# A two-stage decoder kernel: first stage in another order, values of tiles 5 to 7 behind the first gathers, ten small loads in one

## The chip, the cores and the metric

The kernel runs on all 8 NeuronCores of one Trainium2 chip, with no traffic between them. The metric is the device time of the slowest core in microseconds; the executions shown are of the kernel before.

## The reference, cut to what matters

The model is one layer of a decoder trunk on 1024 tokens of width 1024. Only what the kernel's stages mirror is kept here.

```python
z = rmsnorm(x) @ w_in            # q, k, v and the inputs of two convolutions
a = diff_attention(q, k, v, lam) # 4 heads, q and k RMS-normed, causal
u = silu(group_layernorm(causal_depthwise_conv(cf_a * sigmoid(cf_gate), 31 taps)))
c = sc_b * causal_depthwise_conv(sc_c * sc_x, 3 taps)
x = x + concat(a, u, c) @ w_out
# PEER, per token: 8 heads, 16 of 16384 experts each
s_top, i_top = top_k(query @ keys, 16)        # twice per head
sel_s, sel_i = top_k(sums of both, 16)
ue, ve = u_tab[eid], v_tab[eid]               # 128 rows of 2 x 1024 per token
x = x + (softmax(sel_s) * gelu(ue . h)) @ ve
```

## The kernel before, in words

Each core owns 128 tokens, as two pieces of 64 (one from the front of the sequence, one from its end), and works out keys and values of all 1024 tokens itself, in 8 tiles of 128. A tile's keys are 8 steps ("key", n, k) of three 128x512 matmuls each (`project`, line 692: upper and lower parts of x and the weight), its values 8 steps ("value", n, k) in the same way. `key_sums`, `key_norm` and `turn_k` norm a key tile and transpose it: ACT squares, DVE sums, POOL takes the inverse root (`group_norm`, line 609), DVE scales, TensorE transposes (line 680), ACT copies out. `split_x` makes the two parts of a token tile on ACT (line 849) and DVE (line 1156).

The order is written out by hand. `prologue()` returns one list of steps; each engine walks the same list and does its own part of each step (`run`), waiting by semaphores. So an engine meets its instructions in list order, and what stands behind a waiting one waits too. SyncE (SP) has an order of its own, in the function under `@block.sync`: 53 rows of loads and waits. The prologue takes in keys and values, the query projection, both convolutions (the 31 taps of `taps`, line 1052, on DVE), attention of piece 0 (`attention_steps`), the output projection `w_out` (line 749), the second norm (`norm2`, which reads `gain2`), and query, match and choose of the first pair of PEER heads (`query_steps`; `queries` is line 769, `match` line 781, `choose` lines 1189 to 1231). `ROOM` says how many key or value steps are put behind which step of attention.

Then come 128 slots. Each slot is one gather on POOL (line 604) of 128 rows of 8 KB, a dot product on DVE (line 1237), a weighting on ACT (lines 958 to 963) and two 128x512 matmuls that add it up (`expert_sum`, line 797); `slot_steps()` spreads the other head pairs and the whole mixer of piece 1 over the slots. A gather writes into one of 10 buffers: buffers 8 and 9 lie over the convolution weights, four over the upper and lower weights of keys, four over those of values. So gathers 2 to 5 wait for the last key matmul, gathers 6 to 9 for the last value matmul, and gather g from 10 on for the sum of slot g-8. On POOL gathers 0 to 5 stand in the list at the last step of choose, gathers 6 to 9 at the start of the slots. `seed` (line 790) starts the sums.

SP's loads by their lines in the profile: 465 (token tiles), 475 (query weights), 492 to 495 (ten small loads), 500 (convolution weights), 511 (the PEER keys), 521 (w_out), 530 (gain2).

Of the kernel before, what the change touches and what calls it, by code (L numbers as in the profile page):

```python
# [67 lines left out]
AHEAD = [4, 5, 6, 7]  # L68
# [3 lines left out]
DMA_SCRATCH = 1024  # L72

# [36 lines left out]
ROOM = {"scores": 2, "turn_probs": 1, "norm2": 9, "copy_h2": 2, "copy_query": 2}  # L110


def prologue():

    def tile(n, *between):

        steps = kv_steps(n)
        return steps[:KT] + [("turn_k", n - 1)] * (n in (1, 3)) + steps[KT:KT + 2] + list(between) + steps[KT + 2:]

    first = kv_steps(0)  # L120
    steps = [("split_x", 0)] + [("split_w", 0, k) for k in range(KT)] + [("token_rms", 0)]
    steps += first[:KT] + [("split_w", 1, k) for k in range(4)] + [("key_sums", 0)] + [("split_w", 1, k) for k in range(4, KT)]
    steps += [("key_norm", 0), ("split_x", 1)] + first[KT + 2:]
    steps += kv_steps(1)[:KT // 2] + [("own",), ("constants",)] + tile(1, ("token_rms", 1))[KT // 2:]
    steps += [("conv_in", 0), ("split_x", 2), ("conv_in", 1), ("glu",), ("conv_in", 2), ("turn_k", 1), ("conv_in", 3), ("conv_in", 4),
              ("split_x", 3), ("q",)]
    steps += kv_steps(2)[:KT] + [("turn_q",), ("short",)] + kv_steps(2)[KT:] + [("ln_mean",), ("token_rms", 2), ("split_x", 4)]
    steps += tile(3, ("ln_var",), ("token_rms", 3))

    ahead = [step for n in AHEAD for step in kv_steps(n)]  # L130
    turns, splits = [], []

    def turn_keys(wait):
        while turns and len(steps) >= turns[0][1] * wait:
            steps.append(("turn_k", turns.pop(0)[0]))

    def split_tokens():
        while splits and len(steps) >= splits[0][1]:
            steps.append(("split_x", splits.pop(0)[0]))

    def fill(room):

        while room and ahead:
            step = ahead.pop(0)
            split_tokens()
            steps.append(step)
            room -= 1
            while ahead and ahead[0][0] not in ("key", "value"):
                step = ahead.pop(0)
                if step[0] == "key_sums":  # L150
                    turn_keys(0)
                    turns.append((step[1], len(steps) + (10 if step[1] == AHEAD[0] else 13)))
                steps.append(step)
                if step == ("value_out", AHEAD[0]):
                    splits.append((AHEAD[2], len(steps) + 9))

    fill(4)
    steps += [("turn_k", 3)]
    fill(4)
    steps += [("split_x", 5)]  # L160
    for step in attention_steps(0) + query_steps(0, 0):
        if step[0] == "combine_norm":
            turn_keys(0)
        steps.append(step)
        fill(ROOM.get(step[0], 0))
        turn_keys(1)
        split_tokens()
        if step == ("w_out", 0, KT - 1):
            steps.append(("split_x", TT - 1))
        if step[0] == "choose":  # L170
            if step[-1] == 0:

                turn_keys(0)
                steps += [x for x in ahead if x[:2] == ("key", AHEAD[-2])]
            if step[-1] == 2:
                steps.append(("key_sums", AHEAD[-2]))
            if step[-1] == 4:
                steps += [("key_norm", AHEAD[-2])] + [x for x in ahead if x[:2] == ("value", AHEAD[-2])]
                steps += [("turn_k", AHEAD[-2])] + [x for x in ahead if x[:2] == ("key", AHEAD[-1])]
    last = AHEAD[-1]  # L180
    return steps + [("value_out", AHEAD[-2])] + [x for x in ahead if x[:2] == ("value", last)] + [("key_sums", last), ("key_norm", last), ("turn_k", last), ("value_out", last)]
# [26 lines left out]
def psum_jobs():  # L208

    places = {"W": 2, "T": 2, "K": 1, "V": 1}  # L210
    kind = {"own": "T", "conv_in": "T", "q": "W", "turn_q": "T", "key": "K", "value": "V", "turn_k": "T", "ln_mean": "T",
# [3 lines left out]
    for step in EVERY_STEP:  # L215
# [5 lines left out]
        w = kind[name]  # L221
# [34 lines left out]
def build(nc, a, table, out):  # L256
# [15 lines left out]
    at = over.at  # L272
    glu = over.sb("glu", [P, CT, PIECES, HALO + T])
    conv_sq = Memory(nc, at, over.at).sb("conv_sq", [P, CT, PIECES, T])
    gated = over.sb("gated", [P, CT, PIECES, HALO + T])
    conv = over.sb("conv", [P, CT, PIECES, T])
    x_tok = [over.sb(f"x_tok{i}", [P, D]) for i in range(4)]
    ones = over.sb("ones", [P, P])
    same_group = over.sb("same_group", [P, P])
    lam4, lam_product = over.sb("lam4", [P, 4, DH]), over.sb("lam_product", [P, 2, DH])  # L280
    taps_f, taps_s, cols = over.sb("taps_f", [P, CT, CF_TAPS]), over.sb("taps_s", [P, CT, SC_TAPS]), over.sb("cols", [P, CT, 3])
    own_rms, own_sum = over.sb("own_rms", [P, COLS]), over.sb("own_sum", [P, COLS])

# [14 lines left out]
    own_sq = Memory(nc, at, mem.at).sb("own_sq", [P, KT, COLS])  # L298
# [62 lines left out]
    with ExitStack() as ctx:  # L361
# [72 lines left out]
        def x_of(n):  # L434

            return x_ahead[n % 2] if n in AHEAD[:-1] else x_t[n % 2 if n < AHEAD[0] else 0]
# [26 lines left out]
        def _(sp):  # L463
# [15 lines left out]
            for c in range(2):  # L479
# [3 lines left out]
                if c == 0:  # L483
                    for n in range(2):
                        tokens_by_row(n)
# [823 lines left out]
```

## Time and profile before

| | us |
|---|---|
| median of 3 runs | 625.62 (621.89 to 626.36) |
| the profiled execution | 625.91 |
| its span on the slowest core (core 5) | 624.0 |
| spans of the 8 cores | 610.7 to 624.0 |
| TensorE busy / DVE busy | 488.1 / 325.8 |
| mean granted TensorE clock, core 5 | 0.791 |

The span runs from the first to the last instruction of core 5; all times of the trace count from its start. The remaining 1.9 us of the profiled execution lie around the span.

### The profile page before, as it was taken

To read this page: it belongs to the slowest core of one execution; us is meant where nothing else is said; L and a number is where in the kernel's file an instruction comes from. 1 tells how busy PE (TensorE), PEld (TensorE's weight loads), DVE (VectorE), ACT (ScalarE), POOL (GpSimd) and SP (SyncE) were. 2 spreads that over 40 slices of the span, in tenths; PEclk is the share of its full clock that TensorE was granted. 3 is DMA by queue.
4 is the path that set the end of the run, shared out by engine and by line. 5 is a ranking of instruction groups with operands and counts; after the bars stand their busy time and mean duration, and the time that the engine had idled before them with its cause. 6 is when DMAs were issued, how large, how long until landed. Compare 5 with 4: busy or idle time off the path is not lost.

```text
span 624.0 us, 6011 instructions; the slowest of 8 cores (610.7 to 624.0 us)
## 1 busy us (share of the span) xinstructions
PE 488.1 (78%) x1966; PEld 268.1 (43%) x1966; DVE 325.8 (52%) x784; ACT 214.7 (34%) x554; POOL 170.3 (27%) x166
## 2 busy tenths in 40 slices
PE   3898899799998957878598776797785698556665
PEld 2587578565986625535332330362251064001000
DVE  4876655332252084495368439336737535733343
ACT  4622124321113047455134323322522422432222
POOL 3110021110135022233343533224433324343310
PEclk9898999899996587989799895657697557765555
DMA  8885851720049996899999999999999999999994
GB/s 246 276 283 199 270 202 33 280 93 1 1 152 314 346 367 234 299 321 298 345 345 341 342 321 339 330 345 341 338 328 340 341 336 341 339 332 338 343 340 164
DMA packets 27182, 173.82 MB, mean 279 GB/s; under 512 B 3984, under 2 KB 4112, under 8 KB 9104
## 3 DMA queue, kind: packets, MB, share of 16 engines
q0 software_dynamic: 18432, 134.23, 63.3%
q1 hardware_dynamic: 8720, 39.22, 18.4%
q8 instruction: 15, 0.25, 0.1%
q14 instruction: 15, 0.12, 0.1%
HBM read 172.91 MB, written 0.52 MB: 278 GB/s over the span
## 4 chain that ended last, share of the span: by engine, by line
PE 42%; DMA 31%; DVE 12%; ACT 6%; issue 5%; POOL 1%; SPq 1%; DVEq 0%; POOLq 0%; ACTq 0%
DMA rows<-in_table,expert 29%; PE out_ps L692 11%; PE turn_ps L769 10%; PE out_ps L797 9%; DVE rows L1237 5%; PE turn_ps L663 4%; PE wide_ps L749 3%; DMA w_kv<-in_w_kv 2%; PE wide_ps L710 1%; PE wide_ps L671 1%; PE turn_ps L781 1%; ACT act_out L960 1%; ACT diag L963 1%; PE turn_ps L727 1%; DVE best_at L1192 1%
## 5 line engine op out<-in xcount | busy, mean ns | idle before, releaser
L797 PE MATMUL out_ps<-rows,diag 128*64 128x512 f32 x512 | 194.4, 857 | 104.5 <-ACT diag L963 104.3
L1237 DVE CUSTOM_DVE_ANT_0 rows<-rows,h 128x1024 f32<-128x1024 f32 x128 | 156.3, 1225 | 142.2 <-DMA rows<-in_table,expert 140.8
L604 POOL DMA_INDIRECT rows<-in_table,expert x128 | 141.6, 1106 | 274.8 <-PE out_ps L797 245.8
L797 PEld LDWEIGHTS out_ps<-rows,diag 128*64 128x64 f32 x512 | 32.7, 170 | 223.9 <-ACT diag L963 207.9
L958 ACT ACTIVATE act_out<-act_in 128x1 f32<-128x1 f32 x128 | 25.8, 202 | 225.2 <-DVE act_in L1237 225.1
L769 PEld LDWEIGHTS turn_ps<-h2T,wq_pair 128*128 128x128 f32 x320 | 50.2, 248 | 17.0 <-issue 17.0
L769 PE MATMUL turn_ps<-h2T,wq_pair 128*128 128x64 f32 x320 | 52.4, 336 | 0.0
L609 POOL TENSOR_TENSOR group_r<-group_r,minus_half 128x8 f32<-128x8 f32 x11 | 18.5, 1682 | 108.4 <-DVE group_r L1089 108.4
L963 ACT ACTIVATE diag<-ident_dup,act_out 128x64 f32<-128x64 f32 x128 | 44.6, 348 | 4.2
L692 PE MATMUL out_ps<-w_hi,x_hi 128*128 128x512 f32 x80 | 34.4, 430 | 12.6 <-DVE w_kv_lo L1152 12.0
L960 ACT ACTIVATE act_out<-act_out,gate 128x1 f32<-128x1 f32 x128 | 37.7, 295 | 4.3
L769 PEld LDWEIGHTS turn_ps<-h2T,wq_late 128*128 128x128 f32 x192 | 30.4, 249 | 12.9 <-issue 12.9
L692 PE MATMUL out_ps<-w_hi,x_t_lo 128*128 128x512 f32 x80 | 32.5, 406 | 0.0
L692 PE MATMUL out_ps<-w_kv_lo,x_hi 128*128 128x512 f32 x80 | 32.4, 406 | 0.0
L769 PE MATMUL turn_ps<-h2T,wq_late 128*128 128x64 f32 x192 | 32.2, 339 | 0.0
L749 PE MATMUL wide_ps<-w_out,mixed 128*128 128x512 f32 x64 | 30.8, 621 | 0.0
L663 PE MATMUL turn_ps<-own,w_conv 128*128 128x188 f32 (+2 forms) x160 | 23.5, 310 | 5.7 <-issue 5.5
L663 PEld LDWEIGHTS turn_ps<-own,w_conv 128*128 128x128 f32 x160 | 22.9, 204 | 6.4 <-issue 6.3
L692 PEld LDWEIGHTS out_ps<-w_hi,x_hi 128*128 128x128 f32 x80 | 15.9, 199 | 17.6 <-issue 13.1
L1133 DVE TENSOR_REDUCE neg_max<-wide_ps 128x1 f32<-128x512 f32 (+1 forms) x8 | 7.6, 956 | 25.1 <-PE wide_ps L712 25.0
L692 PE MATMUL out_ps<-w_hi,x_ahead_hi 128*128 128x512 f32 x48 | 20.6, 430 | 0.0
L749 PEld LDWEIGHTS wide_ps<-w_out,mixed 128*128 128x128 f32 x64 | 12.0, 199 | 16.4 <-issue 16.4
(160 smaller groups left out, 526.1 us busy)
## 6 DMA issues: line engine op xcount, KB each, us to landing
wq_pair<-in_wq SPq DMA_DIRECT2D x3, 2048.0 KB, 12.2
w_conv<-in_w_conv SPq DMA_DIRECT2D x5, 1024.0 KB, 7.9
w_kv<-in_w_kv SPq DMA_DIRECT2D x8, 512.0 KB, 11.6
x_tok<-in_x_tok SPq DMA_DIRECT2D x8, 512.0 KB, 11.5
w_out<-in_w_out SPq DMA_DIRECT2D x1, 4096.0 KB, 15.4
wq_late<-in_wq SPq DMA_DIRECT2D x2, 2048.0 KB, 15.7
x_t<-in_x_t SPq DMA_DIRECT2D x5, 512.0 KB, 10.4
w_q<-in_w_q SPq DMA_DIRECT2D x1, 2048.0 KB, 22.9
```

The costliest lines, as they stand in the source:

```text
L604: pool.indirect_dma_start(rows[buffer][:], None, table, bass.IndirectOffsetOnAxis(ap=expert[:, g:g + 1], axis=0)).then_inc(gathered[buffer ...
L609: return pool.tensor_tensor(of if to is None else to, of, minus_half[:].broadcast_to(of.shape), ALU.pow)
L663: last = pe.matmul(place("conv_in", j)[:, i * COLS + first:(i + 1) * COLS], w_conv[j % 2][:, k, i * P:(i + 1) * P], own[:, k, first:], sta ...
L692: last = pe.matmul(place(kind, n)[:], x_part[:, k], w_part[:, c, k], start=(k == 0 and i == 0), stop=(k == KT - 1 and i == 2))
L749: last = pe.matmul(place(*job)[:, half * HALF:(half + 1) * HALF], mixed[:, k].rearrange("p c t -> p (c t)"), w_out[:, k, half * HALF:(half ...
L769: last = pe.matmul(place(*job)[:, b * T:(b + 1) * T], wq_places[load_of(s, p)][:, k, b * P:(b + 1) * P], h2T[s][:, k], start=(k == 0), sto ...
L797: last = pe.matmul(sum_place(g // SLOTS, half), diag[g % DIAGS][:], rows[rows_at(g)[0]][:, D + half * HALF:D + (half + 1) * HALF], start=F ...
L958: then(act.activation(at, act_in[:, g % SLOTS:g % SLOTS + 1], ACT.Gelu))
L960: then(act.activation(at, at, ACT.Copy, scale=gate[:, g:g + 1]))
L963: act.activation(diag[g % DIAGS][:], ident_dup[:, 0:T], ACT.Copy, scale=at).then_inc(diag_ready, 1)
L1133: dve.tensor_reduce(neg_max[:, h:h + 1], place("scores", s, h)[:, 0:w], AX.X, ALU.max, negate=True).then_inc(max_ready, 1)
L1237: dve.tensor_tensor_reduce(out=row[:, 0:D], in0=row[:, 0:D], in1=h2[g // SLOTS][:], scale=1.0, scalar=0.0, op0=ALU.mult, op1=ALU.add, accu ...
```

## The change

It writes `prologue()` anew. Values of tiles 5 to 7 go behind the steps of choose, so they stand in the list after gathers 0 to 5; in the kernel before only the values of tile 7 stood there. Values of tile 4 end behind norm2. Keys 1 come before values 0. The 31 taps are cut into five parts among key and value steps, and the query norm into sums and norm.

Key and value steps share two places in the accumulator (`K`) in place of one each, and four of them use the wide places. Tiles 2 and 4 get a token buffer of their own, `x_late`, which lies over the memory of the PEER keys. `w_out` is loaded in two halves. Ten small loads become one, `small`, put together on the host. `gain2`'s load and that of token tile 7 keep their own waits, and stand as before behind what is ahead of them on SP.

```diff
-ROOM = {"scores": 2, "turn_probs": 1, "norm2": 9, "copy_h2": 2, "copy_query": 2}
+ROOM = {"scores": 2, "turn_probs": 1, "norm2": 7, "copy_h2": 2, "copy_query": 1}
...
+    order = key(4) + value(4) + key(5) + key(6) + key(7) + value(5) + value(6) + value(7)
...
+    while order and order[0][:2] != ("value", 5):
+        steps.append(order.pop(0))
+        if steps[-1] == ("key", 6, KT - 1):
+            steps += [("choose", 0, 0, i) for i in range(4)]
+    steps += [("choose", 0, 0, i) for i in range(4, CHOOSE)]
+    late[:] = [(len(steps) + 2 * i, step) for i, step in enumerate(
+        [("key_sums", 5), ("key_norm", 5), ("key_sums", 6), ("turn_k", 5), ("key_norm", 6), ("key_sums", 7), ("turn_k", 6), ("key_norm", 7), ("turn_k", 7)])]
+    while order:
+        fill(1)
...
-    places = {"W": 2, "T": 2, "K": 1, "V": 1}
+    places = {"W": 2, "T": 2, "K": 2}
...
     keys = mem.sb("keys", [P, 2 * PH, N_KEYS])
-    own_sq = Memory(nc, at, mem.at).sb("own_sq", [P, KT, COLS])
+    over = Memory(nc, at, mem.at)
+    x_late, x_late_hi = over.parts("x_late", [P, KT, P]), over.sb("x_late_hi", [P, KT, P], F32R)
...
+            sp.dma_start(small[:], a["small"]).then_inc(small_loaded, 16)
...
             sp.wait_ge(*full("value", 3))
             sp.dma_start(x_mid[:], a["x_own"][0]).then_inc(x_own_loaded, 16)
 
-            sp.wait_ge(*full("value", AHEAD[0]))
-            tokens(AHEAD[2])
+            sp.wait_ge(*full("value", 4))
+            sp.dma_start(keys[:], a["keys_t"]).then_inc(keys_loaded, 16)
 
             sp.wait_ge(*full("turn_probs", 0, HEADS - 1))
             sp.dma_start(gain2[:], a["norm2_g"].broadcast_to([P, D])).then_inc(gain2_loaded, 16)
...
-            sp.wait_ge(*full("value", AHEAD[-2]))
+            sp.wait_ge(*full("value", 5))
+            sp.wait_ge(*full("value", 6))
             query_weights(0, 1)
...
-                pe.wait_ge(*empty("value" if s else "key", TT - 1))
+                pe.wait_ge(*empty("value", TT - PIECES + s))
```

First place: SP's loads around the PEER keys, before. `x_ahead_84` takes token tile 6, `gain_110` is gain2, `x_t_103` takes token tile 7; the semaphore `values0_filled` counts value tiles.

```order
L521 DMA w_out<-in_w_out 128x8192 [waits tok_squared,conv_out_ready]
L524 DMA x_mid<-in_x_own 128x1024 [waits values0_filled]
L465 DMA x_ahead_84<-in_x_t 128x1024 [waits values0_filled]
L530 DMA gain_110<-in_norm_g 128x1024 [waits wide0_filled]
L465 DMA x_t_103<-in_x_t 128x1024 [waits turn1_filled]
L475 DMA wq_pair_80<-in_wq 128x4096 [waits values0_filled]
```

The same stretch of SP in the changed kernel; `kv1_filled` is the place in which value tile 4 is made.

```order
L527 DMA w_out<-in_w_out 128x4096 [waits tok_squared]
L529 DMA w_out<-in_w_out 128x4096 [waits conv_out_ready]
L532 DMA x_mid<-in_x_own 128x1024 [waits kv1_filled]
L535 DMA keys<-in_keys_t 128x2048 [waits kv1_filled]
L538 DMA gain2<-in_norm2_g 128x1024 [waits wide0_filled]
L469 DMA x_t_103<-in_x_t 128x1024 [waits turn1_filled]
L479 DMA wq_pair_76<-in_wq 128x4096 [waits kv0_filled,wide0_filled]
```

The load of the PEER keys moved from the middle of the first stage to a place ahead of gain2 and tile 7, behind the wait for value tile 4. The waits for values 5 and 6 now stand ahead of the second load of query weights.

Second place: POOL around the first gathers, before. `group_r` is the inverse root of a key norm.

```order
L609 TENSOR_TENSOR group_r<-group_r,minus_half 128x8 [waits asked] x2
L604 DMA rows_90<-in_table,expert 128x2048 [waits turn0_filled,expert_ready]
L604 DMA rows_91<-in_table,expert 128x2048
L604 DMA rows_52<-in_table,expert 128x2048 [waits keys0_filled]
L604 DMA rows_53<-in_table,expert 128x2048
L604 DMA rows_56<-in_table,expert 128x2048
L604 DMA rows_57<-in_table,expert 128x2048
L609 TENSOR_TENSOR group_r<-group_r,minus_half 128x8 [waits asked]
L604 DMA rows_54<-in_table,expert 128x2048 [waits values0_filled]
```

The same stretch of POOL in the changed kernel.

```order
L618 TENSOR_TENSOR rms_r<-rms_r,minus_half 128x1 [waits rms2_asked]
L613 DMA rows_86<-in_table,expert 128x2048 [waits turn0_filled,expert_ready]
L613 DMA rows_87<-in_table,expert 128x2048
L613 DMA rows_52<-in_table,expert 128x2048 [waits wide1_filled]
L613 DMA rows_53<-in_table,expert 128x2048
L613 DMA rows_56<-in_table,expert 128x2048
L613 DMA rows_57<-in_table,expert 128x2048
L618 TENSOR_TENSOR group_r<-group_r,minus_half 128x8 [waits asked] x3
L613 DMA rows_54<-in_table,expert 128x2048 [waits kv1_filled]
```

Three inverse roots of key norms (tiles 5, 6 and 7) now stand behind gathers 0 to 5; before, only that of tile 7 did.

## Rows read from the trace of the kernel before

**Rows 1.** Page of the profile: its first line, and the gathers' DMA queue.
```profile
span 624.0 us, 6011 instructions; the slowest of 8 cores (610.7 to 624.0 us)
...
q0 software_dynamic: 18432, 134.23, 63.3%
```
**Rows 2.** Busy time by stretch; last: granted TensorE clock, DMA share, GB/s.
```profile
200.00:210.00 10.00, 10.00 (x43) 8.15 (x44) 0.00 (x0) 0.26 (x1) 0.12 (x1) 0.50 0.99 340
...
245.00:250.00 5.00, 5.00 (x37) 3.88 (x37) 1.19 (x4) 1.69 (x6) 1.97 (x2) 1.00 0.50 152
```
**Rows 3.** Chain that ended last: start, duration, engine, what.
```profile
36.27 5.49 PE out_ps L692 x24
41.77 10.19 PE turn_ps L663 x64
51.95 2.90 issue
54.86 5.44 PE turn_ps L663 x32
...
67.32 3.84 PE turn_ps L663 x32
71.16 6.87 PE wide_ps L671 x16
...
86.35 0.70 DVE group_sum L1088
...
90.01 5.70 PE out_ps L692 x24
...
115.49 0.63 PE wide_ps L719 x4
...
158.05 3.52 PE turn_ps L769 x32
...
189.47 1.98 issue
...
194.02 7.02 PE turn_ps L769 x32
...
279.64 25.40 DMA rows<-in_table,expert
```
**Rows 4.** Timeline of SP's queue: the first and last small load, token tile 7.
```profile
14.79 0.56 SPq L492 DMA_DIRECT2D gain_q<-in_q_norm_g  x1
...
23.08 2.70 SPq L495 DMA_DIRECT2D lam<-in_lam_vectors  x1
...
132.75 0.33 SPq L465 DMA_DIRECT2D x_t<-in_x_t  x1
```
**Rows 5.** Timeline of DVE: taps, start of choose, the expert numbers.
```profile
61.69 9.79 DVE L1052 SCALAR_TENSOR_TENSOR conv<-glu,taps_f,conv 128x128 f32<-128x128 f32 x37
...
168.32 0.49 DVE L1189 MAX8 best<-sub 128x8 f32<-128x128 f32 x2 [9.30 <-ACT sub L943]
...
178.86 0.18 DVE L1226 SCALAR_TENSOR_TENSOR expert<-chosen 128x16 uint32<-128x16 f32 x1
```
**Rows 6.** Timeline of ACT: the table load ahead of the first exp.
```profile
109.59 1.28 ACT L896 ACT_TABLE_LOAD   x1
```
**Rows 7.** Tile x_t: landing times of its five loads of 512 KB.
```profile
DMA to landing us min/median/max: 4.0/10.4/21.2
```
**Rows 8.** Page, DMA issues: the load of w_out.
```profile
w_out<-in_w_out SPq DMA_DIRECT2D x1, 4096.0 KB, 15.4
```
**Rows 9.** Timeline of all engines, from the end of w_out to turn_h2.
```profile
148.63 1.06 ACT L849 ACTIVATE x_hi<-x_t 128x1024 fp32r<-128x1024 f32 x1 [7.96 <-PE wide_ps L749]
...
155.57 1.09 PE L758 MATMUL wide_ps<-ident,h 128*128 128x128 f32 x8 [0.86 <-DVE h L1177]
```
**Rows 10.** Timeline of POOL: gather 2, and the inverse root behind gather 5.
```profile
184.31 0.93 POOL L604 DMA_INDIRECT rows<-in_table,expert  x1 [2.59 <-PE out_ps L692]
...
188.88 1.68 POOL L609 TENSOR_TENSOR group_r<-group_r,minus_half 128x8 f32<-128x8 f32 x1
```

More of the change, by code:

```diff
@@ L106, in attention_steps @@
     return steps + [("add_x", s), ("norm2_squares", s), ("norm2_sum", s), ("norm2", s), ("turn_h2", s), ("copy_h2", s)]
-ROOM = {"scores": 2, "turn_probs": 1, "norm2": 9, "copy_h2": 2, "copy_query": 2}
+ROOM = {"scores": 2, "turn_probs": 1, "norm2": 7, "copy_h2": 2, "copy_query": 1}
 def prologue():
[L115 to L139, printed above, removed]
@@ new lines, in prologue @@
+    key = lambda n: [("key", n, k) for k in range(KT)]
+    value = lambda n: [("value", n, k) for k in range(KT)]
+    steps = [("split_x", 0)] + [("split_w", 0, k) for k in range(KT)] + key(0)
+    steps += [("split_x", 1)] + [("split_w", 1, k) for k in range(KT)] + key(1)
+    steps += [("token_rms", 0)] + value(0) + [("key_sums", 0), ("split_x", 2), ("key_norm", 0), ("value_out", 0)]
+    steps += value(1)[:4] + [("own_squares",), ("turn_k", 0)] + value(1)[4:] + [("key_sums", 1), ("value_out", 1), ("own_root",), ("key_norm", 1)]
@@ L141, in fill, with settle @@
+    steps += [("conv_in", 2), ("turn_k", 3), ("taps", 3), ("split_x", 5), ("conv_in", 3), ("taps", 4), ("split_x", 6), ("conv_in", 4)]
+    order = key(4) + value(4) + key(5) + key(6) + key(7) + value(5) + value(6) + value(7)
+    late = []
+    def settle():
+        while late and len(steps) >= late[0][0]:
+            steps.append(late.pop(0)[1])
     def fill(room):
-        while room and ahead:
-            step = ahead.pop(0)
-            split_tokens()
+        while room and order:
+            settle()
+            step = order.pop(0)
@@ L146, in fill @@
             steps.append(step)
             room -= 1
[L148 to L163, printed above, removed]
+            if step[-1] == KT - 1:
+                n, at = step[1], len(steps)
+                late.extend([(at + 3, ("key_sums", n)), (at + 8, ("key_norm", n)), (at + 13, ("turn_k", n))]
+                            if step[0] == "key" else [(at + 1, ("value_out", n))])
+                late.sort()
+    steps += [("ln_mean",)]
+    start = attention_steps(0)
@@ L164, in prologue @@
+    steps += start[:1] + [("short",), ("ln_var",)] + start[1:2]
+    fill(2)
+    steps += [("ln_out",), ("token_rms", 3)]
+    for step in start[2:] + query_steps(0, 0)[:-CHOOSE]:
+        if step[0] == "combine":
+            steps += [x[1] for x in late]
+            late.clear()
+        settle()
         steps.append(step)
         fill(ROOM.get(step[0], 0))
-        turn_keys(1)
-        split_tokens()
         if step == ("w_out", 0, KT - 1):
             steps.append(("split_x", TT - 1))
[L170 to L179, printed above, removed]
@@ L184 @@
+    while order:
+        fill(1)
+    return steps + [x[1] for x in late]
 PROLOGUE = prologue()
@@ L311, in build @@
     own = over.sb("own", [P, KT, COLS])
+    small = over.sb("small", [P, SMALL])
     mem.at = over.end
@@ new lines, in _ @@
+            tokens(0)
+            weights(0)
+            tokens(1)
+            weights(1)
+            for n in range(2):
+                tokens_by_row(n)
+            tokens(2)
+            sp.dma_start(own[:], a["own_t"]).then_inc(own_loaded, 16)
+            sp.dma_start(small[:], a["small"]).then_inc(small_loaded, 16)
+            for j in range(2):
+                conv_weights(j)
+            sp.wait_ge(*full("value", 0))
+            tokens(3)
+            for n in (2, 3):
+                tokens_by_row(n)
@@ L1035, in product, with taps @@
                 then(last)
-            def taps(into, source, weights, count, bias=None):
-                marks = []
-                for j in range(count):
+            def taps(into, source, weights, count, bias=None, some=None, marks=None):
+                marks = [] if marks is None else marks
+                for j in some or range(count):
                     first = HALO - (count - 1) + j
```

181 lines of the change are left out of this document (97 added, 84 removed).

## The prediction, made before the changed kernel ran

> **What bounds the kernel now.** I read the page first, then the stretches of 5 to 25 us, then the chain of waits, then the timelines of SP, POOL, DVE and ACT around two places. The page shows 134.23 MB of gathers in a span of 624.0 us [rows 1]. At the 340 GB/s of a full stretch [rows 2] they alone take 395 us, so from somewhere on the DMA engines set the pace and only what happens ahead of that counts. The stretches say where: the DMA share is 0.99 at 200 us, but 0.50 between 245 and 250 us [rows 2]. There every gather issued so far has landed. From there on the time left is a fixed number of bytes. The chain agrees: from 189 to 279 us it runs over engines only, and its first long piece of DMA is 25.40 us from 279.64 [rows 3], some eight gathers deep. So the end moves with the engines' work up to about 250 us: the first sums, and ahead of them the last value matmul, which ends at 189.5, the start of the idle 1.98 us [rows 3]. My reading is that it does not move with the first gather, which goes out at about 179.3, right behind the expert numbers [rows 5]. An earlier first gather makes the DMA engines run dry earlier, since gather 10 needs the sum of slot 2.
>
> The measure is therefore the start of the first queries among the slots, 194.0 [rows 3].
>
> **The first stage.** A key or value tile is 24 matmuls, 5.49 us, or 0.69 us a step [rows 3]. Before, q ends at 71.16 + 6.87 = 78.0, with two key and two value tiles and all five convolution inputs done. After, keys 0 to 2 and values 0 to 2 follow each other: key 0 still ends near 17.6, five more tiles are 27.4, the small transposes 1.4, so 46.4; two convolution inputs are 10.2 and q 6.9 [rows 3], so 64; key 3 and value 3 with a transpose 11.5, so 75.5; three inputs at 3.84 [rows 3] and about 1 us of waiting, so 88. The wait of 2.90 ahead of an input goes [rows 3], and with it the slow 5.44 in place of 3.84. Up to here TensorE gains about 14 us on the old order.
>
> Much of that is then lost to DVE. A tap takes 9.79/37 = 0.265 us [rows 5]; 62 are 16.4 us. Before, they ran in one piece beside TensorE's work. Now they start only behind the sums of q, at about 66, and about 8 us of norms, splits and token squares stand between them: they end near 90. Only then can mean, short convolution (DVE), variance, root, silu and exp follow, with two table loads of 1.28 us [rows 6] on ACT in between, about 12 us in all. The first transposes of probabilities come at 102.4, before at 115.5 [rows 3]. Of those 13.1 us, 8 steps or 5.5 us are moved, not saved, so 7.6 us are gained. From these transposes to the end of w_out both lists hold the same work with 8 steps in it: 148.6 - 115.5 = 33.1 [rows 3, 9], plus 1 for a clock that has fallen in the wait. w_out ends at 136.5, before at 148.6.
>
> **Ten loads in one.** SP spends from 14.79 to 25.8 us on the ten issues [rows 4]. TensorE waits for none of them, and the convolution weights behind them are used only at 46 us, so the merge counts 0; its bounds are 0 and a gain of the one wait of 2.90 [rows 3]. The Trainium skill (DMA: Bandwidth & Descriptors, Anatomy of one DMA) gives each transfer about 2 us of fixed cost, so by that rule nine fewer would save up to 18 us if they stood in a row; the trace shows them overlapped, 0.6 to 2.7 us apart.
>
> **SP behind value tile 4.** This is the costliest edit. The keys' load now waits for value 4, as x_late lies where the keys go. The last four steps of value 4 stand on TensorE behind w_out, so they end 2.7 us after it, at 139.2. Queued behind the waiting load on SP are gain2 and token tile 7. Before, they were issued at 131 and 132.8 [rows 4], well ahead. Who waits: ACT and DVE split tile 7 before they touch the sum of w_out, and norm2 reads gain2. A load of 0.5 MB lands in 4.0 at best [rows 7], 4 MB with 0.5 MB beside it in 15.4 [rows 8]: 2.85 us per MB. The three loads, 2 MB together, take 4.0 + 1.5 x 2.85 = 8.3. Tile 7 lands at 147.6. From the split's start to turn_h2 it takes 155.57 - 148.63 = 6.9 [rows 9], so turn_h2 starts at 154.5, before at 155.6. Of the 12.1 us that w_out was ahead 1.1 are left: this wait costs 11. Bounds: 8 (tile 7 first to land) and 15 (x_t's median landing of 10.4 and more).
>
> **From turn_h2 to the first gather.** Before, choose starts at 168.3, 12.7 behind turn_h2 [rows 5, 9]. A transpose (0.5) goes; but TensorE has been idle some 13 us and restarts at the lower clock: 5.44 against 3.84, 1.6 us [rows 3]. Choose starts at 154.5 + 12.7 - 0.5 + 1.6 = 168.3. It loses the key norm that stood in it (1.8) and gather 0 goes out at 177.5, 1.8 earlier. Behind match TensorE has 18 steps of keys, 12.3 us, so key 7 ends at 180.2, before at 184.0 (gather 2 waits for it [rows 10]).
>
> **Three norms behind six gathers.** Gather 2 goes out at 180.5. Before, from gather 2 to the transpose of the last key tile it takes 184.31 to 191.45, 7.1 us: four gathers, then the inverse root at 188.88 [rows 3, 10]. The same 7.1 now stands ahead of turn_k 5, with only three value steps (2.1 us) to cover it: it starts at 187.6, TensorE idle for 5.3. Then each further norm runs sums, root, scale, transpose one after the other: 90.01 - 86.35 = 3.7 us [rows 3]. turn_k 6 at 191.3, turn_k 7 at 195.0, and 0.5 for it. Values 6 and 7 are 11.0, and the clock 0.5: the last value ends at 207.0, before at 189.5. Bounds of the new idle time: 5 (the root of tile 5 slips in while POOL waits for key 7; the list forbids it) and 12.
>
> The query weights for the slots wait for value 6, at 201.5, and land 8.3 later, at 209.9; the queries start there, 2.9 behind the last value (before 4.5).
>
> **The sum.** By milestones, after against before: first transposes of probabilities -13.1; the clock behind that wait +1.0; tile 7 and gain2 late +11.0 (turn_h2 at -1.1); to the start of choose +1.1 (1.6 less 0.5); to the end of key 7 -3.8 (12.3 - 0.4 against 15.7, as value steps no longer stand between); from there to the last value +21.3 (26.8 against 5.5: 11.9 is work moved here, values 5 and 6 and two transposes, 9.4 is new idle time and slow clock); to the queries -1.6. That makes +15.9. The moved work is in it once as a loss and, in the terms before, once as a gain. Against the profiled execution, 625.91, whose span leaves 1.9 us outside [rows 1], this is 641.8, say 642; the median shown, 625.62, differs by 0.3.
>
> **The rivals.** *Queries (0, 0) stay at the lower clock.* Two query blocks of 32 matmuls take 3.52 at the full and 7.02 at the half clock [rows 3]; four blocks are 7 us dearer: 649. For it: between 200 and 210 TensorE is busy all the time and stays at 0.50 [rows 2], having been idle 1.98 before. Against: four us of wide matmuls stand ahead of them now.
>
> *The slots' queries run at the full clock.* Three tiles of values stand right ahead of them. That is 7 us less: 635. The Trainium skill (TensorE: Matmul & The Clock Gate, What's actually happening) says that a busy array gets the full clock back, which is this case; the stretch of 200 to 210 [rows 2] does not agree.
>
> *The first stage gives more.* If DVE's taps end with TensorE's work and the table loads are hidden, up to 8 of the 12 us around them go, and some of norms' idle time: 630, no change that can be told.
>
> *The gathers decide.* If tile 7 is not late (-11) and the DMA engines, not the sums, set the end, the time follows gather 0: 1.8 + 11 earlier, 613. It would hold if the ring of ten buffers never ran empty before the sums begin; against it is the 0.50 at 245 us [rows 2], where it has run empty though the sums began 16 us earlier than I expect now. That SP's wait is real speaks the text of its queue, in which nothing overtakes.
>
> *The change doesn't do what it says:* the values do stand behind the gathers in the list, but gather 0 moves by only 1.8 us; this is in my forecast.
>
> **How the numbers follow.** My forecast 642 (638 to 646) has 0.35, 649 and beyond 0.20, 635 0.19, the 630 of the richer first stage 0.15, 613 0.11. A measurement tells about 1% from no change, 6.3 us: faster ends at 619, slower starts at 632. So faster 0.11, same 0.15, slower 0.74. The range 622 to 655 leaves out 613 and what lies beyond two clock losses.
>
> **What would show it.** In the profile after: on ACT x_hi for tile 7 waiting for DMA, not TensorE, about 10 us; turn_h2 about 18 us behind w_out; TensorE idle about 5 us ahead of turn_k 5, with the inverse root right behind gather 5; the last value near 207; a first gather near 177; a dry DMA stretch ahead of 250 longer than before. I am wrong if tile 7 lands within 4 us of w_out's end, if the last value ends before 195, or if the end moves with gather 0.

## The result, and the profile after

The changed kernel takes 642.43 us (median of 10 runs, 640.64 to 664.07), against 625.42 for the kernel before on the same chip (10 runs). The ratio is 1.030, with a 95% interval from 1.0276 to 1.0325: slower. In some executions of any of these kernels the cores of one die show a lower granted clock and end later; they are left out of every ratio, and the 664.07 is one of them. The forecast was 642.0. The profiled execution took 640.57 us, with a span of 638.6 on core 4; the one of before had 624.0 [rows 1].

Spans and clocks of single cores of the kernel after:

```profile
core 0: 626.2 us, clock 0.791
...
core 4: 638.6 us, clock 0.788
...
core 7: 628.4 us, clock 0.791
```

Cores 0, 3 and 7 end 8 to 12 us ahead of the other five. The other runs of this kernel show the same two groups, on other cores each time. I come back to them, as the forecast did not have two groups.

The chain that ended last, core 4 (start, duration, engine, what), from the end of w_out on; it answers to [rows 3, 5, 9, 10]:

```profile
136.16 2.78 PE out_ps L701 x12
138.96 0.33 SPq L535
...
139.33 0.43 SPq L538
...
139.80 8.40 DMA x_t<-in_x_t
148.23 1.07 ACT x_hi L861
...
155.16 1.97 PE wide_ps L768 x8
...
159.46 7.09 PE turn_ps L779 x64
...
184.56 0.94 POOL rows L613
185.52 1.70 POOL group_r L618
187.32 0.70 DVE qk_norm L1125
188.16 0.69 DVE group_sum L1115
189.19 1.65 POOL group_r L618
...
192.80 1.64 POOL group_r L618
```

Read from the top: w_out ends at 136.2, four value steps follow, and then the chain leaves TensorE for SP's queue: the PEER keys (L535), gain2 (L538), and behind them tile 7. Token tile 7 is issued at 139.80 and lands 8.40 later; the split, the norm and h take 7, and turn_h2 starts at 155.16. Further down stand the last of the gathers and right behind it the inverse root of tile 5, then one norm after the other, 3.6 us each.

What TensorE waited for up to 212 us, the same core:

```profile
PE wide_ps L768 <- DVE h L1208: 14.2, 1, 14.2
...
PE turn_ps L689 <- issue: 5.9, 2, 5.5
...
PE turn_ps L779 <- DMA wq_pair<-in_wq: 2.1, 1, 2.1
PE turn_ps L672 <- issue: 1.9, 1, 1.9
```

The columns are the total, how often, and the longest. It is 14.2 us ahead of turn_h2, where before had 0.86 [rows 9], and 5.5 ahead of turn_k 5. The slots' first queries, and the stretches behind them (columns as in [rows 2]), core 4:

```profile
209.99 6.88 PE L779 MATMUL turn_ps<-h2T,wq_pair 128*128 128x64 f32 x32 [2.11 <-DMA wq_pair<-in_wq]
218.71 7.09 PE L779 MATMUL turn_ps<-h2T,wq_pair 128*128 128x64 f32 x32
```
```profile
210.00:215.00 5.00, 5.00 (x25) 5.00 (x25) 0.00 (x0) 1.38 (x5) 1.61 (x2) 0.53 0.96 251
...
225.00:230.00 5.00, 5.00 (x17) 3.11 (x17) 0.00 (x0) 0.45 (x2) 0.00 (x0) 0.50 0.24 74
```

and the same queries on core 0:

```profile
206.31 3.79 PE L779 MATMUL turn_ps<-h2T,wq_pair 128*128 128x64 f32 x32 [1.31 <-DMA wq_pair<-in_wq]
211.04 3.79 PE L779 MATMUL turn_ps<-h2T,wq_pair 128*128 128x64 f32 x32
```

and gather 10 on POOL, core 4 and then core 0:

```profile
233.75 1.67 POOL L613 DMA_INDIRECT rows<-in_table,expert  x1 [21.84 <-PE out_ps L807]
```
```profile
220.38 1.68 POOL L613 DMA_INDIRECT rows<-in_table,expert  x1 [11.35 <-PE out_ps L807]
```

Core 4 runs two blocks of queries at the lower of the two clocks, 1.2 GHz, and its DMA engines run dry at 225 to 230 us. Core 0 runs them at 2.4 GHz. The two queues meet again at gather 10, which goes out once the sum of slot 2 has freed its buffer: at 233.75 on core 4 and 220.38 on core 0. From there to the end it is 404.9 and 405.8 us. That difference is the thread through all experiments. It is no constant: taken over the eight cores of before, after and every kernel below, the span less the start of gather 10 lies between 403.7 and 416.6 us, so it tells an effect of 10 us, and not one of 3.

### The profile page after: what moved, and what is told of

The parts are those of the page before. It is cut to its first block, busy times and chain, and to the rows that moved or that the text cites. A ratio compares the mean times of both kernels' runs of the same rounds, so it can differ in the third digit from the quotient of the medians.

```text
span 638.6 us, 6009 instructions; the slowest of 8 cores (626.2 to 638.6 us)
## 1 busy us (share of the span) xinstructions
PE 484.0 (76%) x1961; PEld 264.6 (41%) x1966; DVE 325.8 (51%) x784; ACT 214.8 (34%) x554; POOL 168.2 (26%) x166
## 3 DMA queue, kind: packets, MB, share of 16 engines
q0 software_dynamic: 18432, 134.23, 61.7%
## 4 chain that ended last, share of the span: by engine, by line
DMA 37%; PE 33%; DVE 12%; ACT 6%; another core or an unknown queue 5%; issue 4%; POOL 2%; SPq 0%; DVEq 0%; POOLq 0%; ACTq 0%
DMA rows<-in_table,expert 34%; PE out_ps L701 9%; PE out_ps L807 6%; PE turn_ps L779 5%; DVE rows L1268 5%; PE wide_ps L759 3%; PE turn_ps L672 3%; PE wide_ps L701 3%; DMA x_t<-in_x_t 1%; PE wide_ps L680 1%; ACT act_out L977 1%; DMA w_kv<-in_w_kv 1%; ACT diag L980 1%; POOL rows L613 1%
## 5 line engine op out<-in xcount | busy, mean ns | idle before, releaser
L613 POOL DMA_INDIRECT rows<-in_table,expert x128 | 139.0, 1086 | 305.6 <-PE out_ps L807 249.3
L779 PEld LDWEIGHTS turn_ps<-h2T,wq_late 128*128 128x128 f32 x192 | 23.9, 203 | 9.3 <-issue 9.3
L779 PE MATMUL turn_ps<-h2T,wq_late 128*128 128x64 f32 x192 | 25.4, 290 | 0.0
L701 PE MATMUL out_ps<-w_hi,x_hi 128*128 128x512 f32 x40 | 17.4, 436 | 9.7 <-DVE w_kv_lo L1183 9.7
L1187 DVE TENSOR_TENSOR x_t_lo<-x_t,x_hi 128x1024 fp32r<-128x1024 f32 x4 | 4.9, 1225 | 31.2 <-ACT x_hi L861 31.2
L736 PEld LDWEIGHTS turn_ps<-values,probT 128*128 128x128 f32 x96 | 15.2, 245 | 5.8 <-issue 3.2
L736 PE MATMUL turn_ps<-values,probT 128*128 128x128 f32 x96 | 16.4, 336 | 0.6 <-ACT probT L921 0.6
L701 PE MATMUL out_ps<-w_kv_lo,x_hi 128*128 128x512 f32 x40 | 16.7, 417 | 0.0
## 6 DMA issues: line engine op xcount, KB each, us to landing
x_tok<-in_x_tok SPq DMA_DIRECT2D x8, 512.0 KB, 12.7
```

The lines of the kernel that those rows point to most:

```text
L613: pool.indirect_dma_start(rows[buffer][:], None, table, bass.IndirectOffsetOnAxis(ap=expert[:, g:g + 1], axis=0)).then_inc(gathered[buffer ...
L701: last = pe.matmul(place(kind, n)[:, 0:DA], x_part[:, k], w_part[:, c, k], start=(k == 0 and i == 0), stop=(k == KT - 1 and i == 2))
L736: last = pe.matmul(place("outputs", s, h)[:, 0:DV], probT[:, b], values[:, b, h * DV:(h + 1) * DV], start=(b == 0), stop=(b == blocks - 1))
L779: last = pe.matmul(place(*job)[:, b * T:(b + 1) * T], wq_places[load_of(s, p)][:, k, b * P:(b + 1) * P], h2T[s][:, k], start=(k == 0), sto ...
```

## The experiments

All are built from the changed kernel. They ran on other chips than the first comparison, so I compare ratios to the kernel before, run beside them, and milestones in the traces.

**e1: the keys' load last on SP.**

```diff
-            sp.wait_ge(*full("value", 4))
-            sp.dma_start(keys[:], ...)
             sp.wait_ge(*full("turn_probs", 0, HEADS - 1))
             sp.dma_start(gain2[:], ...)
             sp.wait_ge(*full("outputs", 0, HEADS - 1))
             tokens(TT - 1)
+            sp.wait_ge(*full("value", 4))
+            sp.dma_start(keys[:], ...)
```

> On SP the keys' load and its wait for value 4 stand behind gain2 and token tile 7; everything else is the changed kernel. My theory (the wait costs 11 us because gain2 and tile 7 are queued behind it): tile 7 goes out near 121 instead of 139.8, TensorE's idle time ahead of turn_h2 falls from 14.2 to about 5, turn_h2 starts near 143 instead of 155.2, the first gather near 166, the last value ends near 195 and the kernel takes 642 - 12 = 630 to 631 us. Rival (the wait is covered by other work, or the load comes late by itself, since weights and gathers share the queues): turn_h2 stays within 3 us of 155 and the time at 640 to 642.

Measured: 635.26 us, ratio 1.0098 (1.0065 to 1.0132) in place of 1.030, 2.0% or 12.6 us less. SP's queue and turn_h2, core 3:

```profile
119.96 0.33 SPq L469 DMA_DIRECT2D x_t<-in_x_t  x1
138.52 0.33 SPq L541 DMA_DIRECT2D keys<-in_keys_t  x1
```
```profile
142.78 1.09 PE L767 MATMUL wide_ps<-ident,h 128*128 128x128 f32 x8 [2.25 <-DVE h L1207]
```

Tile 7 goes out at 120 in place of 139.8, the idle time is 2.25 in place of 14.2, and the first gather is out at 165.5. The rival, that the wait is covered, falls. So one load, queued ahead of the two that the next stage waits for, is worth about 12.6 of the 17 us; the two intervals together leave some 3 us of doubt on it. turn_h2 moved by 12.4.

**e2: the three norms ahead of the gathers.**

```diff
-                if s == p == 0 and part == CHOOSE - 1:
-                    for g in range(FIRST + RING // 2):
-                        gather(g)
...
-                    for g in range(FIRST + RING // 2, RING + FIRST):
+                    for g in range(RING + FIRST):
```

> On POOL gathers 0 to 5 go behind the three inverse roots of key tiles 5 to 7 instead of ahead of them. Two theories of what sets the end. Engines (end follows the last value matmul, the first sums and gather 10): the first gather goes out about 10 us later, near 188, but TensorE's idle 5.5 ahead of turn_k 5 goes, the last value ends near 202 instead of 206.9 and the time falls by about 5, to 637. Gathers (the end is the first gather plus a fixed number of bytes): the time rises by about 10, to 652.

Measured: 654.31 us, ratio 1.0364 (1.0289 to 1.0438). Against 1.030 that is between 0 and 1.3% more. The -5 of the engines theory would be 1.019 and falls; the +10 of the gathers theory would be 1.043 and still lies inside the interval. The time alone does not settle it, the trace says more. On core 2 the first gather went from 178 to 188.65 and the last value ended at 200.9, both as foretold. But the queries started at 211.2, at the lower clock, and gather 10 went out at 234.21, where the changed kernel has it, at 233.75. The 2 MB of query weights were issued at 195.56, right behind gathers 0 to 5 (188.65 to 195.10), and took 15.7 us to land, where in the kernel after it was 8.5. They took back what the norms gave.

**e3: the key transposes spread over the value steps.**

```diff
-    late[:] = [(len(steps) + 2 * i, step) for i, step in enumerate(
+    late[:] = [(len(steps) + at, step) for at, step in zip(
+        (0, 1, 2, 14, 15, 16, 21, 22, 29),
```

> The transposes of key tiles 5, 6 and 7 stand behind the 10th, 14th and 20th of the 24 value steps instead of the 1st, 2nd and last, so that value matmuls cover the wait for POOL. The gathers stay where they are. Engines theory: TensorE's idle 5.5 ahead of turn_k 5 and the clock loss behind it go, the last value ends near 200 instead of 206.9, the slots' queries start near 203, and the time falls by about 7, to 635. Gathers theory: the first gather stays at 178, and so does the time, at 642.

Measured: 647.80 us, ratio 1.0274 (1.0218 to 1.0329): no change from 1.030. Queries of core 7:

```profile
209.42 7.09 PE L780 MATMUL turn_ps<-h2T,wq_pair 128*128 128x64 f32 x32 [5.91 <-DMA wq_pair<-in_wq]
```

The last value ended at 202.5, 4.4 earlier than on core 4 of the kernel after (3.3 as a mean of the cores) and not 7. And the idle time did not go away: it moved from ahead of turn_k 5 to ahead of the queries, where TensorE now waits 5.91 us for the weights, although these were issued at 196.67 and not 201.53. "The end follows the last value", as my expectation had it, is false.

**e4: both.**

> Both edits together: keys' load last on SP, and the three key transposes spread over the value steps. Engines theory: -12 and -7 add up, the last value ends near 188, the time is near 623, that of the kernel before or a little less. Gathers theory: only the 12 us of the first counts, 630. A third way, an early limit: the first gather is then near 166, and if the DMA engines run dry between 180 and 240 us for longer, the two edits still add, since gather 10 waits for the sum of slot 2.

Measured: 636.19 us, ratio 1.0112 (1.0049 to 1.0175), that of e1. Core 0, the sum's seed and the queries behind it:

```profile
188.16 1.08 PE L800 MATMUL out_ps<-x_mid,ident 128*64 128x512 f32 x4
197.69 7.09 PE L779 MATMUL turn_ps<-h2T,wq_pair 128*128 128x64 f32 x32 [8.45 <-DMA wq_pair<-in_wq]
```

Both edits move what they should, with the last value at 188.2, and then TensorE stands 8.45 us. The new theory: what counts is when the slots' queries start and at which clock, and their start is now the landing of the weights. These wait for value 6 on SP, are issued at 182.4 on this core, and take 15 us for 2 MB that in the kernel after took 8.5, when the first six gathers had landed. Three runs ask for the reason.

**e5: gather 6 waits until the weights have landed.**

```diff
                 if g == FIRST + RING // 2:
                     pool.wait_ge(*full("value", TT - 1))
+                    pool.wait_ge(wq_loaded[1], 16)
```

> From the kernel with both edits, in which TensorE waits 8.45 us for the query weights (issued 182.0, landed near 197) although the last value ends at 188: gather 6 and those behind it wait until these weights have landed. Theory, that gathers 6 to 9 (issued 188) take the queues from the 2 MB of weights: landing falls from 15 to about 8 us, the slots' queries start near 190, and the time is 636 - 6 = 630, or 624 if TensorE then keeps the full clock. Rival, that gathers 0 to 5 ahead of the load are what delays it: the landing stays at 13 to 15 us and the time at 636 or a little above, since gathers 6 to 9 now go out later.

Measured: 637.38 us, ratio 1.0106 (1.0017 to 1.0194). The queries of core 0 started at 196.6 still, and as a mean of the cores at 195.6 in place of 196.7: the rival holds, with 1 us for the theory. Stretches of core 0:

```profile
170.00:180.00 10.00, 7.78 (x37) 6.08 (x37) 3.21 (x6) 1.86 (x3) 5.46 (x5) 1.00 1.01 292
180.00:190.00 10.00, 8.76 (x42) 6.30 (x40) 4.22 (x7) 4.19 (x6) 1.37 (x1) 1.00 1.00 306
190.00:195.00 5.00, 0.00 (x0) 0.00 (x0) 0.00 (x0) 2.15 (x9) 0.00 (x0) 0.88 1.01 352
195.00:200.00 5.00, 3.41 (x16) 3.41 (x17) 0.00 (x0) 0.00 (x0) 2.07 (x3) 0.50 0.32 131
```

With no gather issued behind the weights (only x_mid, 0.5 MB, near 189), the DMA engines are full from 170 to 195 with what was issued ahead. Six gathers of 1.05 MB (134.23 MB in 128 gathers, [rows 1]) and 2.1 MB of weights are 8.4 MB; at 292 to 306 GB/s that is 28 us. The first gather is issued at 165.06, and from 165 to 170 the share is only 0.35, so the bytes move from about 168 on, and 28 behind that is 196.

**e6 and e7: the weights in halves, without and with the hold.** The weights' place holds token tiles 5 and 6, so half of it is free when value 5 is done.

```diff
-            sp.wait_ge(*full("value", 5))
-            sp.wait_ge(*full("value", 6))
-            query_weights(0, 1)
+            for i in range(2):
+                sp.wait_ge(*full("value", 5 + i))
+                for k in (2 * i, 4 + 2 * i):
+                    sp.dma_start(wq_pair[1][:, k:k + 2], ...)
```

> From the kernel with both edits: the half of the query weights whose place is free once value 5 is done is loaded then, the other half after value 6, 1 MB each. Theory, that the end follows gather 10 by about 410 us and gather 10 follows the slots' queries: the weights land near 189 to 192, the queries start there in place of 196 to 198, and the time falls by 5 to 7 to about 630; if the array keeps the full clock through both blocks of queries, by 7 more, to 623. Rival, that the first gather (still 165) sets the end: 636.

> Weights in halves and gather 6 behind their landing, together. If both matter the queries start within 1 us of the last value (188) and run at the full clock: gather 10 near 203 and the time near 615 to 620, below the kernel before. If the landing is set by gathers 0 to 5 alone: as the halves without the hold, 630.

Measured: e6 640.89 us, ratio 1.0119 (1.0033 to 1.0205), and e7 640.55 us, 1.0100 (1.0040 to 1.0161): nothing for either. The first half went out at 172.09 on core 0 of e6, ten us earlier, and its queries still started at 196.61. As means of the cores the queries started at 198.8 in e6 and 196.9 in e7. In these runs an earlier issue does not help while the sum of bytes is the same. The Trainium skill (DMA: Bandwidth & Descriptors, Queues, rings and completion order) says that each DMA engine takes its queues in turn, a packet at a time. I estimate from it, at the 300 GB/s of these stretches: by even shares in bytes the second half, 1 MB issued near 183, would have been in by about 190, and by equal counts of packets (7.3 KB each for the gathers, 4.8 KB for SP's loads) by about 192. The trace shows 196.6, later than either; why is not shown.

**e8: the small load cut back into ten.**

```diff
-            sp.dma_start(small[:], a["small"]).then_inc(small_loaded, 16)
+            for first, size in SMALL_CUTS:
+                sp.dma_start(small[:, first:first + size], ...).then_inc(small_loaded, 16)
```

> The changed kernel with its one small load cut back into ten loads of up to 34 columns each. Theory (the merge is worth 0): SP issues the convolution weights up to 10 us later but they are wanted only at 46 us, the milestones up to the end of w_out (136) stay within 0.5 us, and the time equals that of the changed kernel, a ratio of 1.03 to the kernel before. Rival (nine fixed costs in a row): convolution inputs late, everything 3 us or more later, ratio 1.035 and up.

Measured: 651.35 us beside 639.27 for the kernel before; on this chip the executions of both scatter over 14 us and more, so the times say nothing here. The milestones do. SP's queue, core 4:

```profile
15.00 12.22 SPq L503 DMA_DIRECT2D small<-in_small  x10
27.26 0.94 SPq L491 DMA_DIRECT2D w_conv<-in_w_conv  x2
29.55 0.33 SPq L470 DMA_DIRECT2D x_t<-in_x_t  x1
```

The ten issues hold SP 12.2 us (11.0 before the change [rows 4]), and the convolution weights go out 12.7 later than in the kernel after (14.54). The first transposes of probabilities, as a mean over the cores, are at 102.97 against 102.57, and w_out ends at 136.2 against 135.5, on another chip. On the chip of e8 itself e5, e6 and e7, whose first stage has the one load, show 103.1 to 103.2 and 136.2 to 136.6. So the merge is worth nothing that these milestones show.

**e9: gathers 4 and 5 behind the weights as well.** If bytes decide, fewer must be ahead. On e6:

```diff
-                    for g in range(FIRST + RING // 2):
+                    for g in range(4):
                         gather(g)
...
+                    pool.wait_ge(wq_loaded[1], 64)
-                    for g in range(FIRST + RING // 2, RING + FIRST):
+                    for g in range(4, RING + FIRST):
```

> From the kernel with both edits and the query weights in halves: gathers 4 and 5 no longer stand with gathers 0 to 3 but go out with 6 to 9, once the weights have landed. Theory (the DMA engines serve what was issued at about 300 GB/s, whatever its order, so that 6 gathers and the weights, 8.4 MB from 165 us on, can't be in before 195): with 6.3 MB the weights land near 188 to 190, when the last value ends; the slots' queries start there, gather 10 goes out near 212 if they run at the half clock and near 204 at the full one, and with 410 us behind gather 10 the span is 622 or 614, a ratio to the kernel before of 0.99 or 0.98. Rival (the weights are slow by themselves, or the bytes left at 188 us count): queries at 196 still, or queries earlier but the time at 1.01 as now.

Measured: 626.79 us, ratio 1.0044 (1.0017 to 1.0070): 0.7% under e4 and e6 and almost the kernel before. The intervals overlap and the chips differ, so the milestones carry it. The queries start at 191.5 to 194.9, 192.9 in the mean against 198.8 in e6, although the first gather goes out 4 us later on this chip. Now the cores differ mainly by their clock there; cores 1, 3 and 6:

```profile
191.45 3.99 PE L781 MATMUL turn_ps<-h2T,wq_pair 128*128 128x64 f32 x32 [0.40 <-DMA wq_pair<-in_wq]
...
192.11 3.79 PE L781 MATMUL turn_ps<-h2T,wq_pair 128*128 128x64 f32 x32 [1.87 <-DMA wq_pair<-in_wq]
...
193.75 7.06 PE L781 MATMUL turn_ps<-h2T,wq_pair 128*128 128x64 f32 x32 [3.55 <-DMA wq_pair<-in_wq]
```
```profile
core 1: 611.9 us, clock 0.786
...
core 3: 615.1 us, clock 0.795
...
core 6: 624.8 us, clock 0.769
```

**e10: no idle time ahead of the queries.** That clock, tried alone, on the changed kernel.

```diff
+                if (s, p, b) == (0, 1, 0):
+                    pe.wait_ge(*empty("value", 5))
+                    for i in range(8):
+                        pe.matmul(place("value", 5)[:, 0:HALF], ident[:], kT[:, 0, 0:HALF], ...)
```

> The changed kernel, with 8 further matmuls of 128x512 ahead of the slots' first queries, whose result nothing reads, so that TensorE is not idle while it waits for the weights. Theory (the idle time of 1.3 to 3 us ahead of the queries decides whether they run at the full or the half clock): all cores run both blocks in 3.79 us in place of 7.09 each, gather 10 goes out at 220 to 222 on all, as on cores 0, 3 and 7 of the changed kernel, and the time falls by about 11 us, a ratio of 1.01 in place of 1.03. Rival (the many small matmuls themselves, or what ran before, pull the clock down): five of the cores keep 7.09 and the ratio stays at 1.03.

Measured: 644.85 us, ratio 1.0337 (1.0265 to 1.0408). Core 2:

```profile
209.51 7.13 PE L777 MATMUL wide_ps<-kT,ident 128*128 128x512 f32 x16
216.48 3.68 PE L783 MATMUL turn_ps<-h2T,wq_pair 128*128 128x64 f32 x32
```

The mechanism is right and my price was wrong. All eight cores ran the queries at 3.68 and 3.79 us, where five of eight ran at the lower clock in the kernel after. But the eight matmuls became 16 instructions of 0.45 us, 7.1 us for a wait of about 2. From the last value to gather 10 it is 22 us on this core, 26.9 on core 4 of the kernel after: 5 gained, not 11. The rest went into the first stage, which on this chip was later in every kernel with the new order (last section), so the ratio shows nothing of it.

**e11: half the taps.**

```diff
-                some = range(CF_TAPS * i // TAP_STEPS, ...)
+                some = [j for j in range(CF_TAPS * i // TAP_STEPS, ...) if j % 2 == 0]
```

> The changed kernel without every second tap of the 31-tap convolution, 30 instructions or 8 us less on DVE (this part of the convolution is left out). My theory (the taps end at 91 and TensorE's own work of the first stage at 88, so only the last 3 us of DVE's are bare): the first transposes of probabilities move from 102.7 to about 99.8, w_out's end from 136.2 to 133.3, and the time falls by 3. Rival (DVE alone sets the end of the first stage): everything 8 us earlier, 102.7 to 94.7. Third: no gain at all, as mean and variance wait for something else.

This kernel leaves out every second tap, so its convolution is not the reference's.

Measured: 645.01 us beside 624.63 for before; I use the milestones against e9 and e10, which ran beside it and share its first stage. First transposes of probabilities, mean of the cores: 104.7 against 107.2 and 107.0. End of w_out: 138.1 against 140.4 and 140.1. That is 2.1 to 2.5 of the 8 us taken away; on cores 4 to 7 alone it is 1.8 to 2.9. My 3 is near; "DVE alone" falls. What holds the rest is TensorE (see the section on the prediction).

**e12: three gathers first.** On e9, gather 3 moved as well: `range(3)` for `range(4)`.

> From the last kernel but with gather 3, too, behind the landing of the query weights, so that three gathers go out first. In that kernel TensorE waited 0.3 to 4.3 us for the weights; four cores with a wait of up to 1.9 ran both blocks of queries in 3.79 us each and had spans of 612 to 617, two with 3.6 and 4.3 ran them in 7.09 and set the end at 624 to 625. Theory: the weights land 3 us earlier, near 189 to 191, no core waits longer than about 1.5 us, all run at the full clock, gather 10 goes out near 205 on all, and with 407 to 410 us behind it the slowest span is 615 to 618, the time 617 to 620, a ratio of 0.99. Rival (the gathers' bytes now bind: 1 MB less is in by the time the sums begin, and the queue no longer runs dry): the time loses 3 us for the later gather and stays at 625 to 628, a ratio of 1.00 to 1.005.

Measured: 627.20 us, beside 630.48 for the kernel before on this chip, ratio 0.9950 (0.9918 to 0.9982). This is the one version that is under both: by 0.5% under the kernel before, too little to count as faster at a bound of 2%, and by some 3.4% under the changed one (0.995 against 1.030, each against before on its own chip). In us it equals e9 (626.79); it is the kernel before that is slower on this chip. Part of each expectation shows. The weights are in by 187 to 191 us, and the time is that of the rival. Core 2, gathers 3 and 10:

```profile
188.53 1.02 POOL L614 DMA_INDIRECT rows<-in_table,expert  x1 [8.52 <-DMA wq_pair<-in_wq]
...
203.73 1.67 POOL L614 DMA_INDIRECT rows<-in_table,expert  x1 [6.71 <-PE out_ps L809]
```
```profile
230.00:250.00 20.00, 18.61 (x123) 12.64 (x121) 8.17 (x17) 8.70 (x21) 6.73 (x6) 1.00 1.00 336
```

Gather 10 is 30 us earlier than on core 4 of the kernel after, and the dry stretch is gone: the DMA share is 1.00 where [rows 2] had 0.50. On this core 416.1 us follow gather 10, on core 6 with its gather 10 at 213.16 only 408.7. Over the cores of this run gather 10 lies between 201.9 and 213.4 and the span between 613.7 and 621.9, so an earlier gather 10 now brings about half of what it moves. That fits the rival, by which the bytes begin to bind. What I expected for the slowest span, 615 to 618, came out at 621.9. Three cores still fell to the lower clock within the queries.

## Why the prediction was right, and where it was not

The step that carries it, SP behind value tile 4, is confirmed twice. In size: the landing of 8.3 measured 8.40, tile 7 at 147.6 was 148.2, turn_h2 at 154.5 was 155.2. And by e1: forecast cost 11; undone, turn_h2 starts 12.4 earlier and the time falls by 12.6.

The first stage went as worked out. First transposes of probabilities 102.4, measured 102.7 on core 4; the taps' end near 90, measured 90.8; w_out's end 136.5, measured 136.2. One part was mis-sized at no cost. The last convolution input, core 4:

```profile
86.03 5.51 PE L672 MATMUL turn_ps<-own,w_conv 128*128 128x132 f32 x32 [1.88 <-issue]
```

It waited 1.9 and not 1 and took 5.51 in place of 3.84, so TensorE's own part ended at 91.5 and not 88, and the taps do not outlast it by 3 us. In e11 DVE, with half the taps, waits for TensorE at this place, core 5:

```profile
93.20 0.42 DVE L1146 TENSOR_TENSOR conv<-conv,turn_ps 128x256 f32<-128x256 f32 x1 [1.70 <-PE turn_ps L709]
```

So of 8 us of taps only 2 to 3 come back. The merge at 0 is borne out by e8. The rival of slow queries (0, 0) falls: the 64 matmuls took 7.09 us, twice the 3.52 of the full clock.

From turn_h2 to the last value: first gather 177.5, measured 178.1; key 7 at 180.2, measured 180.5; idle time ahead of turn_k 5 of 5.3, measured 5.5; the further norms at 3.7, measured 3.6; the last value at 207.0, measured 206.9; the slots' queries at 209.9, measured 209.99. The step is +16.0 against a sum of +15.9.

From the queries to the end the forecast took the rest as fixed. It gained 1.4: from the queries to gather 10 it is 23.8 in place of 24.4 us, and behind it 404.9 in place of 405.6. The span grew by 14.6. For the profiled execution the sum said 641.8, and it took 640.57. That the median, 1.9 above it, lies on the forecast is in part luck.

Two steps I had not right. First, the rival of queries at the full clock was put as one case for the kernel, 7 us less. In truth it happened on cores 0, 3 and 7 and not on the others, and it is worth more than 7: from the queries to gather 10 core 0 takes 14.1 us and core 4 takes 23.8. The two blocks account for 6.4 of it, the other work of TensorE in that stretch for the rest. Only the slowest core counts, and some core had the lower clock in every run, so the time did not show it. The trace of before held it already: there cores 4 and 5 ran both blocks at the lower clock, six cores ran the second at 3.79 us, and I had read core 5 alone. Second, I argued that the end follows the engines' work "ahead of them the last value matmul". It follows the queries behind it. Where weights and value end together, as here, the two can't be told apart; e2, e3 and e4 tell them apart, and in each the last value moved by 3 to 19 us while the time followed the queries. That the end does not move with the first gather is borne out in e2 only by the trace: there it went out 10 us later and gather 10 at the same place, while the time, between 0 and 1.3% more, leaves up to 8 us open. And the first gathers do move the end by another way, which I did not have: their bytes stand ahead of the query weights (e4 to e9).

## What to carry to other kernels

Before a wait is put into a queue that works in order, look at what is queued behind it: here a load that nobody missed held back two that everyone waited for. An idle stretch removed from one place must be looked for at the next one: the 5 us ahead of the key transposes went straight into the wait for the query weights. And here a long transfer issued while the DMA engines were full landed no earlier than the bytes issued ahead of it, so look for those that nobody needs yet and hold them back.

## What the runs showed of the hardware

*The clock of the slots' queries.* The same 32 matmuls of 128x64 take 3.79 us at 2.4 GHz or 7.09 at 1.2, in before, after and all experiments, and it goes by core and by execution. In e10, with no idle time ahead, all eight cores had the full clock. With a wait of 3.55 us and more ahead, in e3, e4, e5 and e9, every one had the lower; in e8 3.63 gave 5.67. Below that the idle time alone does not decide: 1.31, 1.34 and 1.30 us gave 3.79 in the kernel after and 1.40 gave 6.32; 1.38 gave 3.79 on core 0 of e9 and 5.11 on core 7; 1.87 gave 3.79 in e9 and 1.88 gave 5.07 in e12. In the blocks between 3.79 and 7.09 the clock changed within the block. The Trainium skill (TensorE: Matmul & The Clock Gate, What's actually happening) lists two states of this clock, the lower one for an idle array; e10 and the long waits agree. It says also that activity releases the throttle. On core 4 of the kernel after it did not: the granted clock stays at 0.50 with TensorE busy for 5.00 of 5.00 us from 215 to 230. On core 7 of before it did, behind a sum's seed of four matmuls at the lower clock:

```profile
190.70 1.98 PE L790 MATMUL out_ps<-x_mid,ident 128*64 128x512 f32 x4
192.61 4.04 PE L769 MATMUL turn_ps<-h2T,wq_pair 128*128 128x64 f32 x32
...
197.59 3.79 PE L769 MATMUL turn_ps<-h2T,wq_pair 128*128 128x64 f32 x32
```

What parts the two cases is open.

*A busy TensorE whose clock is held down.* On the chip of e9 to e11 the first stage, which the new order packs without a gap, lost 4 us, and on that of e12 about 3. The stretch from 20 to 50 us on core 5, first in the kernel after, then in e9:

```profile
20.00:50.00 30.00, 30.00 (x146) 25.56 (x145) 24.86 (x42) 13.18 (x18) 7.23 (x5) 1.00 0.97 325
```
```profile
20.00:50.00 30.00, 30.00 (x124) 25.03 (x123) 24.26 (x41) 12.35 (x17) 5.60 (x4) 0.85 0.92 311
```

Both are busy all the time, but one has 146 instructions done and the other 124, at a mean granted clock of 0.85. In stretches of 5 us it is 0.81 to 0.93 there. All eight cores of e9 show it (0.84 to 0.90), and all of e12 on its chip (0.87 to 0.91). The kernel before, on the chip of e9, was as fast as on the first (624.63), though no trace of it there was taken. The cause, and whether a first stage with gaps escapes it, stay open.
